# Macaron decoder layer on eight cores: first columns without dummy products, and ten norms summed in four column strips of the array

## What was changed

It has five parts. The dummy products inside the first columns go, and more of them stand ahead of these. The sum of the first norm moves into the middle of the first columns, with 16 matmuls of 288 columns into `psum[3]`. Ten of the other norms (`QUARTERED`: x of tiles 2 to 4, M of tiles 1 to 4, Y of tiles 0, 1 and 3) are summed with a 128x32 matrix, each quarter of the tokens in a strip of 32 columns of the array (`tile_position`); ACT then handles 128 partitions of a quarter of the tokens, and SP writes one partition of each strip to DRAM and reads it back spread over all partitions. The last part of the output is scaled and stored in four batches of two blocks. And the order's cost of `hld` for tile 0 goes from 3.3 to 7.3, which with the new events gives another order.

```diff
+END_BATCH = (4, 2)
+QUARTERED = [("x", _t) for _t in range(2, NT)] + [("M", _t) for _t in range(1, NT)] + [("Y", _t) for _t in (0, 1, 3)]
+Z_ROW = {n: i for i, n in enumerate(QUARTERED)}
+def scaled_by(n, t):
+    return ("zld" if (n, t) in QUARTERED else "ex", n, t)
...
+        if (n, t) in QUARTERED:
+            o.add("sp", ("zst", n, t), 1.0, [("ex", n, t)])
+            o.add("sp", ("zld", n, t), 1.0, [("zst", n, t)])
...
-            o.add("sp", ("hld", m, c), 3.3, [("mm", m, 2 * c + 1)])
+            o.add("sp", ("hld", m, c), 3.3 if m else 7.3, [("mm", m, 2 * c + 1)])
...
+            def first_sums_of_squares(n):
+                for k in range(KC):
+                    pe.wait_ge(*done("sq", "x", 0, k))
+                    for h in range(2):
+                        last = pe.matmul(psum[3][:, h * BANK:h * BANK + n], lhsT=ones[:], rhs=first_square(k)[:, h * n:(h + 1) * n],
+                                         start=(k == 0), stop=(k == KC - 1))
+                last.then_inc(s_step["st"], 1)
...
-            pe.wait_ge(*landed("hx", 0, 0))
-            warm(4)
+            for c, n in enumerate((4, 8, 5)):
+                pe.wait_ge(*landed("hx", 0, c))
+                warm(n)
...
-                if k < KC - 2:
-                    warm(1)
+                if k == KC - 3:
+                    first_sums_of_squares(n)
...
+                    if ev[1:] in QUARTERED:
+                        n = TL[t] // 4
+                        for part in parts:
+                            for i in range(4):
+                                last = pe.matmul(ps[32 * i:32 * i + 32, 0:n], lhsT=ones[:, 0:32], rhs=part[:, i * n:(i + 1) * n],
+                                                 start=(part is parts[0]), stop=(part is parts[1]), tile_position=(0, 32 * i))
...
+                if ev == ("up", 0, 1):
+                    pe.wait_ge(*done("ln", "x", 0))
...
+                    if (n, t) in QUARTERED:
+                        src, dst = in_slot(("st", n, t))[:, 0:TL[t] // 4], rs[RS_OF[n, t]][:, 0:TL[t] // 4]
...
-                    for k in range(4 * c, 4 * c + 4):
+                    b, n = ENDS[h]
+                    nk = END_BATCH[h]
+                    for k in range(nk * c, nk * c + nk):
...
+                elif kind == "zst":
+                    _, n, t = ev
+                    sp.wait_ge(*done("ex", n, t))
+                    a, q = Z_ROW[n, t] * TMAX, TL[t] // 4
+                    sp.dma_start(out=z_d[:, a:a + 4 * q].rearrange("o (s q) -> (o s) q", q=q),
+                                 in_=rs[RS_OF[n, t]][0:128:32, 0:q]).then_inc(s_zst, 16)
+                elif kind == "zld":
+                    _, n, t = ev
+                    sp.wait_ge(s_zst, 16 * zcount[n, t])
+                    a = Z_ROW[n, t] * TMAX
+                    sp.dma_start(out=rs[RS_OF[n, t]][:, 0:TL[t]],
+                                 in_=z_d[:, a:a + TL[t]].to_broadcast([128, TL[t]])).then_inc(s_z, 16)
```

More of the change, by code:

```diff
@@ L449, in norm @@
             o.add("act", ("wld", t), 0.2, [("sq", n, t, KC - 1)])
-        o.add("act", ("ln", n, t), act_us(t), [("st", n, t), ("wld", t) if (n, t) == ("W", LT) else None])
-        o.add("act", ("ex", n, t), act_us(t), [("ln", n, t)])
+        us = act_us(t) if (n, t) not in QUARTERED else 0.1 + 0.2e-3 * TL[t]
+        o.add("act", ("ln", n, t), us, [("st", n, t), ("wld", t) if (n, t) == ("W", LT) else None])
+        o.add("act", ("ex", n, t), us, [("ln", n, t)])
+        if (n, t) in QUARTERED:
+            o.add("sp", ("zst", n, t), 1.0, [("ex", n, t)])
+            o.add("sp", ("zld", n, t), 1.0, [("zst", n, t)])
     def ffn(q, late):
@@ L541, in last_part @@
             o.add("act", ("yex", h), 0.1 + 0.8 * us, [("yln", h)])
-            for c in range(2):
-                o.add("dve", ("yf", c, h), 0.1 + 4 * us, [("yex", h)] + [("yg", k, h) for k in range(4 * c, 4 * c + 4)], 3)
+            w = END_BATCH[h]
+            for c in range(KC // w):
+                o.add("dve", ("yf", c, h), 0.1 + w * us, [("yex", h)] + [("yg", k, h) for k in range(w * c, w * c + w)], 3)
                 o.add("sp", ("yo", c, h), 3.3, [("yf", c, h)])
@@ L562, in x_norm @@
         for k in range(KC):
-            o.add("dve", ("uf", q + 1, k), fma_us(t), [("ex", "x", t), ("xs", t, 1, k) if t > 1 else None, prev], 3)
+            o.add("dve", ("uf", q + 1, k), fma_us(t), [scaled_by("x", t), ("xs", t, 1, k) if t > 1 else None, prev], 3)
         for c in range(4):
@@ L796, in build @@
     h_d = nc.dram_tensor("h1", [128, KC * SEQ], F32).ap()
+    z_d = nc.dram_tensor("rms", [1, len(QUARTERED) * TMAX], F32).ap()
+    zcount = {ev[1:]: i + 1 for i, ev in enumerate(ev for ev in sp_seq if ev[0] == "zst")}
+    assert [ev[1:] for ev in sp_seq if ev[0] == "zld"] == list(zcount)
     with ExitStack() as st:
@@ L837, in build @@
         s_end = sem("last_out_stored")
+        s_zst = sem("rms_stored")
+        s_z = sem("rms_spread")
         def done(*ev):
@@ L975, in tensor_program @@
                         last.then_inc(s_step[ev[0]], 1)
-                if k < KC - 2:
-                    warm(1)
-            for ev in pe_seq[2:]:
+                if k == KC - 3:
+                    first_sums_of_squares(n)
+            for ev in pe_seq[3:]:
                 kind, t = ev[0], tile_of(ev)
@@ L998, in tensor_program @@
                     continue
-                if ev == ("st", "x", 0):
-                    for k in range(KC):
-                        pe.wait_ge(*done("sq", "x", 0, k))
-                        for i in range(4):
-                            last = pe.matmul(first_sums(i), lhsT=ones[:], rhs=first_square(k)[:, i * TL[0] // 4:(i + 1) * TL[0] // 4],
-                                             start=(k == 0), stop=(k == KC - 1))
-                    last.then_inc(s_step["st"], 1)
-                    continue
                 if kind == "st":
@@ L1178, in scalar_program @@
                         act.wait_ge(*done("st", n, t))
-                        for i in range(2):
-                            src = psum[i][:].rearrange("p (h n) -> p h n", h=2)[:, :, TL[0] // 2:3 * TL[0] // 4]
-                            half_rs = rs[RS_OF[n, t]][:, i * TL[0] // 2:(i + 1) * TL[0] // 2]
-                            last = act.activation(out=two(half_rs), in_=src, func=AF.Ln, bias=EPS, scale=1.0)
+                        last = act.activation(out=two(rs[RS_OF[n, t]][:, 0:TL[t]]), in_=first_sums(), func=AF.Ln, bias=EPS, scale=1.0)
                         last.then_inc(mine, 1)
@@ L1411, in vector_program @@
                         dst = uT[t % 2][:, k, 0:TL[t]] if kind == "um" else hT[:, k, 0:TL[t]]
-                    dve.wait_ge(*done("ex", n, t))
+                    if (n, t) in QUARTERED:
+                        dve.wait_ge(s_z, 16 * zcount[n, t])
+                    else:
+                        dve.wait_ge(*done("ex", n, t))
                     src = h_first(k) if n in ("x", "M") and t == 0 else hT[:, k, 0:TL[t]]
@@ L1613, in sync_program @@
                 sp.wait_ge(s_out[c], 16 * (NT - 1))
-            sp.wait_ge(s_end, 16 * 2 * len(ENDS))
+            sp.wait_ge(s_end, 16 * sum(KC // w for w in END_BATCH))
         block = st.enter_context(nc.Block())
```

27 lines of the change are left out of this document (15 added, 12 removed).

## The computation

```python
def rmsnorm(x, g):
    return x * rsqrt(mean(x * x, axis=-1) + 1e-6) * g          # over the 1024 channels of one token

def reference(x, ...):                                         # (8, 4096, 1024) float32
    h = x
    h = h + 0.5 * swiglu(rmsnorm(h, ffn1_norm), ...)           # the norm called "x": 1024 -> 2816 -> 1024
    u = rmsnorm(h, mix_norm)                                   # the norm called "M"
    z = u @ w_in                                               # split into seven parts of 1024
    # mixer A: GLU, causal depthwise convolution of 31 taps, LayerNorm ("L0", "L1"), silu, @ a_w_out
    # mixer B: B * conv3(C * x), @ b_w_out
    h = h + (sigmoid(g_a) * y_a + sigmoid(g_b) * y_b) @ w_o
    h = h + 0.5 * swiglu(rmsnorm(h, ffn2_norm), ...)           # the norm called "W"
    return rmsnorm(h, final_norm)                              # the norm called "Y"
```

## The kernel as it stood

| | |
|---|---|
| median of 3 runs | 2997.96 us (2997.44 to 2999.6) |
| the profiled execution, its own time | 3012.69 us |
| its span, slowest core (core 7) | 3011.1 us |
| spans of cores 0 to 3 | 2993.9, 2995.9, 2994.2, 2995.0 us |
| spans of cores 4 to 7 | 3006.4, 3009.9, 3009.1, 3011.1 us |
| PE, DVE, ACT, POOL busy on core 7 | 99%, 79%, 26%, 11% |

### Its profile

The page is one execution under the profiler, slowest core; times in us unless marked ns, Lnnn a source line. Parts: engine busy times, 40 slices in busy tenths (PEclk is TensorE's granted clock), DMA queues, the critical chain, the costliest instruction groups (busy, mean ns, idle before and its releaser), DMA issues.

```text
span 3011.1 us, 47553 instructions; the slowest of 8 cores (2993.9 to 3011.1 us)
## 1 busy us (share of the span) xinstructions
PE 2988.5 (99%) x17154; PEld 1682.8 (56%) x17154; DVE 2391.3 (79%) x2477; ACT 791.6 (26%) x1035; POOL 318.4 (11%) x606
## 2 busy tenths in 40 slices
PE   8999999999999999999999999999999999999998
PEld 6755567775444444444444444445664454557676
DVE  4479996899999538999987337999998259999553
ACT  2221233322113314112123214212224141124313
POOL 1101011111001000000001000001111000011110
PEclk9999999999999999999999999999999999999999
DMA  9985499989546567547746566445975564549975
GB/s 176 175 176 97 74 171 165 195 131 196 90 66 134 86 142 145 85 72 154 148 77 133 89 124 145 83 82 104 196 138 94 101 124 70 103 74 166 167 113 99
DMA packets 110883, 373.14 MB, mean 124 GB/s; under 512 B 11968, under 2 KB 14144, under 8 KB 110656
## 3 DMA queue, kind: packets, MB, share of 16 engines
q0 software_dynamic: 86688, 277.91, 57.4%
q1 hardware_dynamic: 23680, 92.02, 9.7%
q10 hardware_dynamic: 288, 0.17, 0.0%
HBM read 614.37 MB, written 33.55 MB: 215 GB/s over the span
## 4 chain that ended last, share of the span: by engine, by line
PE 98%; DMA 1%; DVE 0%; issue 0%; ACT 0%; DVEq 0%; POOL 0%; ACTq 0%; SPq 0%; POOLq 0%
PE ps L1068 96%; PE ps L1031 1%; PE ps L1016 1%; DMA hT<-h 1%; DMA wslot<-wpack 0%; PE ps L972 0%; PE ps L1003 0%; DVEq L798 0%; PE ps L956 0%; DVE acc L1540 0%; DVE region L1534 0%; DVE hT L1547 0%; ACT fs L1160 0%; DVE uT L1425 0%; DVE region L1316 0%
## 5 line engine op out<-in xcount | busy, mean ns | idle before, releaser
L1068 PE MATMUL ps<-uT,wslot 128*128 128x480 bf16 (+2 forms) x11104 | 1964.1, 339 | 0.4 <-DVE uT L1425 0.4
L1068 PEld LDWEIGHTS ps<-uT,wslot 128*128 128x128 bf16 x11104 | 1089.6, 98 | 857.2 <-issue 0.8
L1441 DVE SCALAR_TENSOR_TENSOR acc<-abuf,vecs_sb,acc 128x960 f32<-128x960 f32 (+2 forms) x1200 | 1219.9, 1062 | 15.0 <-ACT acc L1227 2.7
L1068 PE MATMUL ps<-region,wslot 128*128 128x480 bf16 (+2 forms) x4016 | 716.5, 340 | 0.0
L1563 POOL DMA_DIRECT2D wslot<-wpack x598 | 315.8, 528 | 2645.3 <-PE ps L1068 2616.0
L1068 PEld LDWEIGHTS ps<-region,wslot 128*128 128x128 bf16 x4016 | 394.7, 98 | 312.5
L1091 ACT ACTIVATE ff<-ps 128x960 f32<-128x960 f32 (+2 forms) x197 | 171.7, 872 | 823.7 <-PE ps L1068 823.2
L1324 DVE TENSOR_TENSOR region<-ff,ps 128x960 bf16<-128x960 f32 (+2 forms) x219 | 218.7, 999 | 95.9 <-PE ps L1068 92.4
L1068 PE MATMUL ps<-acc,wslot 128*128 128x480 bf16 (+2 forms) x1632 | 278.2, 330 | 0.7 <-DVE acc L1540 0.4
L1068 PEld LDWEIGHTS ps<-acc,wslot 128*128 128x128 bf16 x1632 | 159.7, 98 | 112.4 <-issue 2.6
L1340 DVE SCALAR_TENSOR_TENSOR hT<-ps,hT 128x960 f32<-128x960 f32 (+2 forms) x136 | 141.3, 1039 | 12.6 <-PE ps L1068 12.5
(11 more groups left out here) (94 smaller groups left out, 984.8 us busy)
## 6 DMA issues: line engine op xcount, KB each, us to landing
wslot<-wpack POOLq DMA_DIRECT2D x398, 512.0 KB, 5.9
wslot<-wpack POOLq DMA_DIRECT2D x160, 352.0 KB, 4.3
region<-xT SPq DMA_DIRECT2D x32, 480.0 KB, 7.0
hT<-xT SPq DMA_DIRECT2D x12, 960.0 KB, 21.2
h<-hT SPq DMA_DIRECT2D x12, 960.0 KB, 10.2
hT<-h SPq DMA_DIRECT2D x12, 960.0 KB, 6.5
outT<-hT SPq DMA_DIRECT2D x12, 960.0 KB, 12.7
wslot<-wpack POOLq DMA_DIRECT2D x44, 256.0 KB, 5.9
```

The source lines that it names most:

```text
L1068: last = pe.matmul(ps[:, h * BANK:h * BANK + n], lhsT=lhs, rhs=rhs[:, h * n:(h + 1) * n], start=(k == 0), stop=(k == nk - 1))
L1441: dve.scalar_tensor_tensor(out=a, in0=ab_at(m, j, k, TL[m]), scalar=vcol(V_ADW + j * CA + k), in1=a, op0=ALU.mult, op1=ALU.add).then_inc(m ...
```

## On the chip

The kernel needs nearly the same time, 0.21% less.

The changed kernel takes 2991.92 us (median of 15 runs), the kernel before 2998.0 in 15 runs on the same chip; the ratio is 0.9979, with a 95% interval of 0.9971 to 0.9987. That is 6.1 us less, and a forecast of 2991.2. The profiled execution took 2992.16 us. Its slowest core is core 1, with 2990.5 us; core 1 of before had 2995.9, so I compare these two.

The account below looks back on a forecast made before the run. PE, busy for 2988.5 of 3011.1 us, was taken to bound the kernel. Savings of 2.5 + 3.0 + 0.8 + 0.5 = 6.8 us took 2998.0 to 2991.2, with a range of 2987.5 to 2996.5.

Parts of the forecast that it names:

- The first columns: Start of the kernel: sooner first columns and first norm's sum save 2.5 us, between 0.9 and 2.9.
- the 6.0 us: First columns with the first norm's sum inside: 13824 columns take 6.00 us if the clock is up from the first.
- thirteen should do: Dummies ahead of the first columns: eight are marginal for raising PE's clock, eight plus five should suffice.
- The strips: Ten norm sums on PE in four column strips: 3.0 us saved, bounds 2.2 and 5.4.
- The estimate of 3.2x: Ten sums in four strips: 7.24 us would become 2.3, 5.0 saved before any drain.
- The roots by way of DRAM: Store and load of norms' roots: 3 to 16 us per pair, 18 booked, so costed at nothing.
- the new order makes PE wait: Rival, chance 0.08 shared with a late root: the new order makes PE wait for taps on DVE; no size of its own.
- Tile 0's W norm: Tile 0's second half: wait at W's sum goes, 0.4 us comes at the gate; net 0.8, bounds -0.4 and 1.2.
- The end: Last output part scaled and stored in four pieces: end comes 0.5 us sooner, bounds 0 and 0.9.
- the change is worth over 0.2%: Whole kernel: faster by over 0.2%, under 2992.0 us, given a chance of 0.55.

Follow-up runs that it names:

- no_early_dummies: Changed kernel without the thirteen dummies behind x's second and third quarters; first block behind the first columns at 23.6 to 25.2 us, against 22.2 to 24.0.
- three_dummies: Changed kernel with three dummies instead of five behind the third quarter of x; 2995.97 us, ratio 0.9980 to the kernel before.
- strips_only: Kernel before with only the strips and their order added, start, `hld` cost and end as they were; 3000.07 us, ratio 0.9993 to the kernel before.
- no_strips: Changed kernel with no norm summed in strips; 2997.07 us, ratio 0.9986 to the kernel before.
- old_hld: Changed kernel with the order's cost of `hld` for tile 0 back at 3.3; 2992.53 us, ratio 0.9968 to the kernel before.
- uf_first: Changed kernel with three dummies for five and tile 0's W scaling put ahead of `glu` on DVE; 2991.59 us, ratio 0.9965 to the kernel before.
- two_strips: Changed kernel with each of the ten norms in two strips of 64 columns instead of four of 32; 2992.87 us in one execution.
- old_end: Changed kernel with the last part in two batches of four blocks; 7.3 to 7.4 us from last matmul to span end, against 6.7 to 6.8.
- full_again: The changed kernel run again without edit on another chip; lowest 2991.2 us, ratio 0.9965 to the kernel before.

## Afterwards

### Why the prediction came out as it did

**1. The first columns: 2.5 forecast, 2.2 on core 1** (2.5 on core 7, 3.0 on core 0). The clock was up, the sum was where I had it and the 6.0 us are 6.06. The step that failed is "thirteen should do". They ran at the low level to their last on cores 0, 1 and 7, since the clock rose only at the first column, and they held the first column up by 0.84 us on core 1, where I had allowed 0.25. Two things made it so: the second quarter of x was there at 12.22 on core 1, not at the 11.30 of the earlier trace rows, and the third one at 15.23, not at 15.51, so eight slow dummies ended (12.28 + 3.5) after the third quarter had landed and five more slow ones followed. The dummies still are a gain over none (no_early_dummies); that three are better than five is not shown (three_dummies). On the latest core over all executions the term was 3.4, not 2.5: this one was sized too small, and core 7 of this pair hit the forecast by chance. The weights kept up: no wait on core 1, 0.2 us on core 0.

**2. The strips: 3.0 forecast, 3.2 measured**, of 4.2 in the groups and 1.0 around them. The strips overlap in full. I had taken the cost of entering and leaving from an isolated matmul, one to two times 0.16 us; it is 0.12 for filling and 0.10 around, 0.22 in all. The Trainium skill (TensorEngine Tiling (Array Packing), Key Properties) has it that a change of the tiling mode drains the engine, and each norm changes it twice. The trace agrees with that on the way in (0.09 us ahead of the group) and shows next to nothing on the way out (0.01). The estimate of 3.2x from the Trainium skill (TensorE: Matmul & The Clock Gate, Measured speedup vs the span model) compares with 7.24 / 2.98 = 2.4x for the groups by themselves, since these are so short that 0.12 us is a third of each.

**3. The roots by way of DRAM: nothing forecast, nothing measured.** The first pair took 16.4 us, just over my upper bound of 16 and under the 18 booked; the last store was followed by its load after 3.6 us. No wait of PE or DVE is named after a root.

**What I gave a chance of 0.08 and no place in the sum**: "the new order makes PE wait". It does, 1.3 us besides the gate, and this is the largest miss in the middle of the kernel. By measured terms the sum would have been 2.2 + 3.2 + 0.7 + 0.65 = 6.75, as forecast. At M of tile 2, two taps in place of one now stand on DVE between the last add and the split whose result PE wants, with one product (L1537, before L1501) behind them. Core 1, before and now:

```profile
930.05 1.21 DVE L1441 SCALAR_TENSOR_TENSOR acc<-abuf,vecs_sb,acc 128x960 f32<-128x960 f32 x1
...
932.25 1.15 DVE L1400 TENSOR_TENSOR fs<-rs,fs 128x960 bf16<-128x960 f32 x1
```

```profile
926.22 2.54 DVE L1477 SCALAR_TENSOR_TENSOR acc<-abuf,vecs_sb,acc 128x960 f32<-128x960 f32 x2
928.67 1.15 DVE L1537 TENSOR_TENSOR region<-ff,ps 128x960 f32<-128x960 f32 x1
929.74 1.15 DVE L1433 TENSOR_TENSOR fs<-rs,fs 128x960 bf16<-128x960 f32 x1
```

`lo` ends at 930.90 and PE's sum starts at 931.14. Before, `lo` ended at 933.40, 0.64 us ahead of the sum. The strips alone (strips_only) and the rest alone (no_strips) do not have this wait; it takes both. In old_hld DVE has one tap there again, and in no_strips and uf_first, which have two as well, PE's sum stands one block later. The other three waits, 0.7 us, come with the strips: strips_only has them and no_strips does not. Two of these sums stand earlier in PE's order than before (tiles 2 and 4), and all nearly vanish in two_strips, where PE comes later. So of the 3.2 us some 0.7 were lost again, and the strips are worth 2.5. I had looked at two places of the new order and let the rest stand at zero.

**4. Tile 0's W norm: 0.8 forecast, 0.7 measured**, with the wait of before gone (1.4 us) and a new one of 0.72 for my 0.4. The missed piece is DVE's delay by the four taps ahead of the first `glu`: I had counted from the end of PE's block, as if DVE stood idle there. uf_first shows that the position of the last `uf` is the cause.

**5. The end: 0.5 forecast, 0.65 measured.** DVE ends as long after PE as before (3.57 us for 3.58). What is shorter is the last store's flight, 2.7 us for 3.4, with 240 KB in it for 480; the earlier pieces stood in its way less than I had reckoned. old_end puts it on the four pieces alone.

So the median came within 0.7 us, and core 1's own gain of 5.4 is 1.4 below the sum: 1.3 of it are waits at places that I had not walked through, 0.3 the start; the strips and the end were sized 0.35 too small. That the median is nearer is in part luck. With the 3.4 us of the latest core for the start in place of 2.2, the terms make 6.6, of which the median shows 6.1: a start that gave more than forecast covered most of the waits that I had left out. The 0.5 between stays open. Nor does the interval (0.9971 to 0.9987) settle that the change is worth over 0.2%, as I had it.

### What to carry to other kernels

A small sum that only feeds a broadcast can go through the array in column strips: count its columns divided by the strips, plus a fixed 0.2 us for each entry. What it saves is worth less where PE then waits for the next result of another engine. When a planner's costs change, compare its order everywhere with that of before and cost every place where an engine's operand now stands behind one more chained instruction, not only the place that the edit aims at. Count dummy products at the low rate when asking whether they end before the work is ready, since on the late core they ran at the low rate to their last. And where the start differs by 1 us from one execution to the next, take it from several before giving a change of a few tenths a sign.

### What the runs showed of the hardware

- Column strips run side by side whether neighbouring matmuls are in different strips or in the same one (0.32 and 0.33 us for a sum), and 64-column and 32-column strips have the same fixed cost (0.12 us in the group, 0.09 ahead of it, 0.01 behind).
- Taps that each read the one before start 1.33 us apart (5.20 us for four, 1.21 for one), 0.12 more than one lasts, while a tap with another instruction behind it is followed after 1.13 (930.81 to 931.94 on core 1); `uf`, which don't depend on each other, start 0.73 apart and last 0.81.
- The first block of slab 1 was reached on core 1 at 23.9 us in one execution of the changed kernel and at 22.3 in another (full_again).
- The same eight and five dummies took 4.25 us on core 2 and 5.71 on cores 0 and 1 of one execution: the clock's rise differs from core to core by more than the few tenths on which this change turns.
